# Up-projections of both feed-forward layers as seven half-depth products in place of eight, in two passes over the sequence, with the weight sums made on GpSimd

## The diff under test

Weights w1 and w3 and the normalised activations of the feed-forward layers become float16. The hidden tiles are taken in pairs, 11 to a layer, and a layer runs in two passes q: pass 0 for token blocks 0 and 1 over all pairs, pass 1 for blocks 2 and 3 with the pairs in reverse order. For a pair, two token blocks and two halves of the model dimension (4 chunks), the 2 x 2 x 2 block product is made from seven products of four matmuls each, for w1 and for w3, in place of eight. Products 1, 6, 7 and 4 accumulate in one bank, 5 and 3 in a second, 2 in a third. After products 1, 6 and 7 ScalarE copies the bank to a float32 tile of CT; VectorE adds the banks of products 2, 5 and 3 to those tiles; Silu and the gating multiply then give HID. The activation sums (TS and one freed half of hT) are four float16 subtractions of 128 x 2048 on VectorE for each pass. The weight sums S1 to S4 are four GpSimd operations of 128 x 1024 for each pair. The pairs 0 and 1 of the first layer's pass 0 and pair 0 of the second layer's stay as they were (plain). The weights are loaded in each pass, but the last three pairs of pass 0 stay for pass 1. The down-projection has two PSUM banks where it had three, and shares them with the norms' sums. At the end of the second layer the last token block is no longer handled in two halves of 256 tokens. The centring and a part of the rotary work move from VectorE to ScalarE, and the buffers of the stages in between are placed anew.

```diff
-GROUPS = [6, 6, 5, 5]
-FIRST = [0, 6, 12, 17, 22]
+NP = 11
+PFIRST = ((0, 2, 5, 8, 11), (0, 3, 6, 9, 11))
...
+def plain(which, q, j):
+    return q == 0 and j < (2 if which == 0 else 1)
...
+    def pair(q, j, n):
+        at = j - PFIRST[q][group_of(q, j)]
+        k = spread(n, 4 if at == 2 else 5) + [0]
+        k = [k[0], k[4], k[2], k[3], k[1]]
+        early = (which, q, j) != (0, 0, 2)
+        def it(kind, *what):
+            seq.append((kind, q, j) + what)
+        slot()
+        it("mul", 0, 1)
+        it("mul", 0, 2)
+        it("keep", 0, 1)
+        first = (q, j) == (1, 0)
+        if first:
+            it("mul", 1, 1)
+            it("mul", 1, 2)
+            fill(k[4])
+            k[4] = 0
+        it("mul", 0, 5)
+        if not first:
+            it("mul", 1, 1)
+        it("add", 0, 11)
+        it("keep", 1, 1)
+        it("mul", 0, 6)
+        if not first:
+            it("mul", 1, 2)
+        it("keep", 0, 2)
+        slot()
+        it("silu", 11)
+        it("add", 1, 11)
+        if early:
+            weights(q, j, 1)
+        fill(k[4])
+        slot()
+        it("mul", 0, 7)
+        it("mul", 1, 5)
+        it("mul", 1, 6)
+        it("keep", 0, 3)
+        it("add", 0, 22)
+        it("keep", 1, 2)
+        fill(k[0])
+        slot()
+        if early:
+            weights(q, j, 2)
+        it("mul", 0, 4)
+        it("silu", 21)
+        fill(k[3])
+        slot()
+        it("silu", 22)
+        it("mul", 1, 7)
+        it("mul", 0, 3)
+        it("keep", 1, 3)
+        it("add", 1, 22)
+        if early:
+            weights(q, j, 3)
+        fill(k[2])
+        it("gate", 11)
+        slot()
+        it("add", 0, 12)
+        it("silu", 12)
+        it("mul", 1, 4)
+        it("gate", 22)
+        fill(k[1])
+        slot()
+        it("mul", 1, 3)
+        it("gate", 21)
+        it("add", 1, 12)
+        if early:
+            weights(q, j, 4)
+        it("gate", 12)
+        if not early:
+            for k in range(1, 5):
+                weights(q, j, k)
...
+        for tb in (2, 3):
+            if tb == 3:
+                seq.extend([("A", 0, 0), ("A", 0, 1)])
+            for oc in range(KC):
+                seq.append(("down", 1, 3, tb, oc, 0, TB))
+                if tb == 3 and oc == 1:
+                    nmm(after, 2)
+                if tb == 3 and oc == 4:
+                    seq.extend([("head", 0), ("conv", 0)])
     else:
-        for o in (0, 256):
-            for oc in range(8):
-                down(3, 3, oc, o, 256)
-                if o == 0 and oc == 1:
-                    nsum(after, 2)
-                if o == 0 and oc == 4:
+        for tb in (2, 3):
+            for oc in range(KC):
+                seq.append(("down", 1, 3, tb, oc, 0, TB))
+                if tb == 3 and oc == 3:
                     nmm(after, 2)
-                if o == 0 and oc == 7:
-                    nprod(after, 2, 0)
-                if o == 256 and oc == 1:
-                    nprod(after, 2, 1)
-                if o == 256 and oc == 4:
-                    nmm(after, 3, 0, 256)
-        nprod(after, 3, 0, 0, 256)
-        nprod(after, 3, 1, 0, 256)
-        nmm(after, 3, 256, 256)
-        nprod(after, 3, 0, 256, 256)
-        nprod(after, 3, 1, 256, 256)
+        nprod(after, 2, 0, 4)
+        nmm(after, 3)
+        nprod(after, 2, 4, 4)
+        nprod(after, 3, 0, 8)
...
-    W13 = buf("W13", 96, BF16, 9 * 2048)
-    W2 = buf("W2", 132, BF16, 9 * 1024)
-    STMP = buf("STMP", 162, F32, 3 * TB)
+    HT16 = buf("hT16", 64, F16, NTB * KC * TB)
+    TS = buf("TS", 96, F16, 3 * 2048)
+    W = buf("W", 108, F16, 3 * WSLOT)
+    W2 = buf("W2", 150, BF16, KC * 768)
+    CT = buf("CT", 182, F32, 7 * TB)
...
-    UP, DOWN, NRM = (0, 1, 2, 3), (4, 5, 6), (7,)
+    UP, DOWN, TAIL, NRM = (0, 1, 2, 3), (6, 7), (2, 5, 6, 7), (6, 7)
+    BANK = {1: 0, 6: 0, 7: 0, 4: 0, 2: 1, 5: 2, 3: 2}
...
+        def product(which, q, j, r, k):
+            ta, tb = 2 * q, 2 * q + 1
+            first = "ffn1_norm" if which == 0 else "ffn2_norm"
+            for par in range(2):
+                s = 2 * wplace(q, j) + par
+                pe.wait_ge(w13_in[s], w13_in[s].at(which, *loaded(q, j)))
+            pe.wait_ge(scaled, scaled.at(first, ta, 256 if which == 0 and q == 0 else 0))
+            part = {1: "A11", 2: "A12", 3: "S4", 4: "A22", 5: "S1", 6: "S2", 7: "S3"}[k]
+            if part[0] == "S":
+                pe.wait_ge(wsum, wsum.at(which, *loaded(q, j), int(part[1])))
+            if k >= 4:
+                t = {4: 4, 5: 1, 6: 2, 7: 3}[k]
+                pe.wait_ge(tsum, tsum.at(which, q, t))
+                act = tpart(q, t)
+            else:
+                if k == 3:
+                    pe.wait_ge(scaled, scaled.at(first, tb, 256 if which == 0 and q == 0 else 0))
+                act = (half(ta, 0), half(ta, 1), half(tb, 1))[k - 1]
+            w = wpart(q, j, r, part)
+            name = ("W", which, q, j, r, k)
+            b, bank = open_tile(name, (3 * r + BANK[k],))
+            group(bank[:, :], [(w[:, i, :], act[:, i * TB:(i + 1) * TB]) for i in range(4)], start=k in (1, 2, 5)).then_inc(
+                made[b].sem, made[b].on(name))
...
+        def keep(which, q, j, r, s):
+            free_tile(which, q, j, {1: 11, 2: 12, 3: 22}[s])
+            b, k = tiles[("W", which, q, j, r, {1: 1, 2: 6, 3: 7}[s])]
+            act.wait_ge(made[b], k)
+            act.e.activation(ctile(r, s), banks[b][:, :], AF.Copy).then_inc(taken[b].sem, taken[b].on("W", which, q, j, r, s))
+        def silu(which, q, j, tile):
+            if tile == 21:
+                free_tile(which, q, j, 21)
+                b, k = tiles[("W", which, q, j, 0, 4)]
+                act.wait_ge(made[b], k)
+                act.e.activation(ctile(0, 4), banks[b][:, :], AF.Silu).then_inc(taken[b].sem, taken[b].on("W", which, q, j, 0, 4))
+            else:
+                b, k = tiles[("W", which, q, j, 0, {11: 2, 22: 5, 12: 3}[tile])]
+                act.wait_ge(taken[b], k)
+                c = ctile(0, {11: 1, 12: 2, 22: 3}[tile])
+                act.e.activation(c, c, AF.Silu).then_inc(silu_a.sem, silu_a.on(which, q, j, tile))
...
+        def token_sum(which, q, k):
+            ta, tb = 2 * q, 2 * q + 1
+            first = "ffn1_norm" if which == 0 else "ffn2_norm"
+            o = 256 if which == 0 and q == 0 else 0
+            for t in (ta, tb):
+                dve.wait_ge(scaled, scaled.at(first, t, o))
+            if q:
+                t = tiles[("W", which, 0, NP - 1, 1, {1: 5, 2: 6, 3: 7, 4: 4}[k])]
+                dve.wait_ge(made[t[0]], t[1])
+            elif k == 3:
+                t = tiles[("up", 0, 3, 1, 0, 1) if which == 0 else ("up", 1, 1, 1, 0, 1)]
+                dve.wait_ge(made[t[0]], t[1])
+            elif which == 1 and k == 1:
+                for j in range(4):
+                    dve.wait_ge(px_in[j], px_in[j].at(3, j))
+                t = tiles[("xo", NTB - 1, KC - 1)]
+                dve.wait_ge(made[t[0]], t[1])
+            if k in (2, 4):
+                dve.wait_ge(tsum, tsum.at(which, q, k // 2))
+            if k == 3:
+                dve.wait_ge(tsum, tsum.at(which, q, 1))
+            x, y = {1: (half(tb, 0), half(ta, 0)), 2: (half(tb, 1), tpart(q, 1)), 3: (half(tb, 1), half(tb, 0)),
+                    4: (half(ta, 1), tpart(q, 2))}[k]
+            dve.e.tensor_tensor(tpart(q, k), x, y, ALU.subtract).then_inc(tsum.sem, tsum.on(which, q, k))
...
+        def add_part(which, q, j, r, tile):
+            b, k = tiles[("W", which, q, j, r, {11: 2, 22: 5, 12: 3}[tile])]
+            t = tiles[("W", which, q, j, r, {11: 1, 22: 7, 12: 6}[tile])]
             dve.wait_ge(made[b], k)
-            before = ("down", which, g - 1, tb, oc, 0)
+            dve.wait_ge(taken[t[0]], t[1])
+            c = ctile(r, {11: 1, 12: 2, 22: 3}[tile])
+            dve.e.tensor_tensor(c, banks[b][:, :], c, ALU.add).then_inc(taken[b].sem, taken[b].on("add", which, q, j, r, tile))
+        def gate_hidden(which, q, j, tile):
+            par, tb = tile // 10 - 1, 2 * q + tile % 10 - 1
+            n = NP * q + j
+            if n >= 5:
+                q0, j0 = divmod(n - 5, NP)
+                t = tiles[last_down(which, q0, group_of(q0, j0))]
+                dve.wait_ge(made[t[0]], t[1])
+            to = hid(q, j, par, tb)
+            if tile == 21:
+                t = tiles[("W", which, q, j, 0, 4)]
+                b, k = tiles[("W", which, q, j, 1, 4)]
+                dve.wait_ge(taken[t[0]], t[1])
+                dve.wait_ge(made[b], k)
+                dve.e.tensor_tensor(to, banks[b][:, :], ctile(0, 4), ALU.mult).then_inc(
+                    taken[b].sem, taken[b].on("gate", which, q, j))
+            else:
+                b, k = tiles[("W", which, q, j, 1, {11: 2, 22: 5, 12: 3}[tile])]
+                dve.wait_ge(taken[b], k)
+                dve.wait_ge(silu_a, silu_a.at(which, q, j, tile))
+                s = {11: 1, 12: 2, 22: 3}[tile]
```

(211 more changed lines are left out.)

726 lines of the change are left out of this document (361 added, 365 removed).

## The computation

```python
def swiglu(h, w1, w3, w2):
    return (jax.nn.silu(h @ w1) * (h @ w3)) @ w2          # 1024 -> 2816 (twice) -> 1024

x = x + 0.5 * swiglu(rmsnorm(x, ffn1_norm), ffn1_w1, ffn1_w3, ffn1_w2)
...                                                        # retention || RG-LRU, merged; memory cross-attention
x = x + 0.5 * swiglu(rmsnorm(x, ffn2_norm), ffn2_w1, ffn2_w3, ffn2_w2)
return rmsnorm(x, final_norm)
```

## Where the time went without the edit

| | us |
|---|---|
| median of 3 runs | 1777.3 |
| their range | 1776.35 to 1936.25 |
| profiled execution, its own time | 1778.3 |
| its span on the slowest core | 1776.7 |
| TensorE busy | 1688.3 (95%) |
| VectorE busy | 916.9 (52%) |
| ScalarE busy | 673.6 (38%) |
| GpSimd busy | 272.0 (15%) |
| mean busy share of the DMA engines, 1380 to 1740 us | 22% |
| chain of waits that ended last: TensorE, VectorE, issue, ScalarE | 75%, 11%, 6%, 5% |

### Its profile

How to read it: one execution, slowest core, us unless ns; L and a number is a source line. 1 busy time by engine, 2 the same in 40 slices (tenths; PEclk the granted TensorE clock), 3 DMA queues, 4 the chain that set the end, 5 groups by cost and what they waited for, 6 DMA issues and landing times.

```text
span 1776.7 us, 24441 instructions; the slowest of 8 cores (1769.8 to 1776.7 us)
## 1 busy us (share of the span) xinstructions
PE 1688.3 (95%) x8200; PEld 795.3 (45%) x8200; DVE 916.9 (52%) x1491; ACT 673.6 (38%) x1080; POOL 272.0 (15%) x306
## 2 busy tenths in 40 slices
PE   5899999999998999999998899999999999999996
PEld 3444444554443444444444444443444444444443
DVE  3567554322368665565666443487853323333357
ACT  4431112122446676657676643344431111111134
POOL 1100001110001333233333344200010000000000
PEclk9999999999999999999999999999999999999999
DMA  7815527664456443423223548632260420420014
GB/s 168 183 22 80 113 72 128 99 92 80 108 126 140 67 88 56 92 45 61 47 45 46 135 96 190 182 85 36 42 101 0 72 36 1 71 36 13 6 48 143
DMA packets 84536, 144.52 MB, mean 81 GB/s; under 512 B 30528, under 2 KB 53056, under 8 KB 80704
## 3 DMA queue, kind: packets, MB, share of 16 engines
q0 software_dynamic: 25344, 62.40, 24.4%
q1 hardware_dynamic: 59072, 80.56, 16.5%
HBM read 165.74 MB, written 33.55 MB: 112 GB/s over the span
## 4 chain that ended last, share of the span: by engine, by line
PE 75%; DVE 11%; issue 6%; ACT 5%; DMA 2%; POOL 1%; DVEq 0%; ACTq 0%; SPq 0%; POOLq 0%
PE bank L770 72%; DVE hT L1435 2%; DVE T L1669 1%; DVE T L1668 1%; DVE T L1667 1%; DMA W<-f_w 1%; DVE SQN L1416 1%; DMA X<-x 1%; ACT SQN L1100 1%; DVE X L1578 1%; DVE X L1435 1%; POOL MU L1943 1%; ACT VS L1288 0%; ACT L1228 0%; ACT MU L1271 0%
## 5 line engine op out<-in xcount | busy, mean ns | idle before, releaser
L770 PE MATMUL bank<-hT,W 128*128 128x512 bf16 (+1 forms) x2912 | 634.8, 373 | 8.7 <-DVE hT L1435 3.2
L770 PEld LDWEIGHTS bank<-hT,W 128*128 128x128 bf16 x2912 | 285.3, 98 | 333.0 <-issue 12.6
L770 PE MATMUL bank<-HID,W 128*128 128x512 bf16 (+1 forms) x1448 | 328.5, 374 | 11.5 <-DVE X L1578 10.6
L1569 DVE TENSOR_TENSOR HID<-bank,STMP 128x512 bf16<-128x512 f32 (+1 forms) x182 | 122.1, 673 | 408.5 <-PE bank L770 361.4
L1149 ACT ACTIVATE STMP<-bank 128x512 f32<-128x512 f32 (+1 forms) x182 | 105.3, 581 | 538.0 <-PE bank L770 537.8
L1578 DVE SCALAR_TENSOR_TENSOR X<-bank,X 128x512 f32<-128x512 f32 (+1 forms) x264 | 175.5, 674 | 114.4 <-PE bank L770 111.7
L770 PEld LDWEIGHTS bank<-HID,W 128*128 128x128 bf16 x1448 | 141.1, 98 | 173.8 <-issue 16.7
L1100 ACT ACTIVATE SQN<-X 128x1024 bf16<-128x1024 f32 (+1 forms) x84 | 79.5, 971 | 143.0 <-DVE X L1578 53.8
L770 PE MATMUL bank<-hT,GW 128*128 128x512 bf16 x512 | 119.9, 379 | 10.7 <-DVE T L1669 6.2
L770 PE MATMUL bank<-hT,RW 128*128 128x512 bf16 x512 | 119.3, 379 | 5.0 <-DVE SG L1684 4.7
L770 PE MATMUL bank<-hT,LW 128*128 128x512 bf16 x512 | 116.4, 379 | 4.9 <-DVE hT L1435 2.8
(11 more groups left out here) (186 smaller groups left out, 1786.9 us busy)
## 6 DMA issues: line engine op xcount, KB each, us to landing
W<-f_w POOLq DMA_DIRECT2D x44, 512.0 KB, 7.4
W<-f_w POOLq DMA_DIRECT2D x44, 256.0 KB, 10.2
park<-X SPq DMA_DIRECT2D x4, 2048.0 KB, 11.7
gate_scr<-GU SPq DMA_DIRECT2D x64, 128.0 KB, 3.1
GIN<-gate_scr SPq DMA_DIRECT2D x8, 1024.0 KB, 8.4
X<-park SPq DMA_DIRECT2D x4, 2048.0 KB, 18.6
X<-x SPq DMA_DIRECT2D x7, 1024.0 KB, 12.7
out<-X SPq DMA_DIRECT2D x12, 512.0 KB, 3.7
```

The source lines that it names most:

```text
L770: ins = pe.e.matmul(out, w, m, start=start and i == 0, stop=stop and i == len(pairs) - 1, skip_group_check=True)
L1569: dve.e.tensor_tensor(hid(tb, gm, o, n), banks[b][:, 0:n], s, ALU.mult).then_inc(taken[b].sem, taken[b].on(m, tb))
```

## Measured

The kernel now needs 3.7% more time.

| | before | changed |
|---|---|---|
| the four runs of the changed kernel, us | | 1850.5, 1852.4, 1856.5, 1827.3 |
| median, us | 1777.3 | 1851.4 |
| ratio to before, 95% interval | | 1.037, 1.030 to 1.044 |
| profiled execution's own time / its span on the slowest core | 1778.3 / 1776.7 | 1850.5 / 1848.9 |

Some runs of most kernels here, the one before too, have a die that is much longer at a lower granted clock, and the experiments' times are medians of the other runs. So what the change itself did is about +50 us, where -61 was forecast.

A forecast was written before the change was run, and what follows sets the result against it. The prediction took TensorE to bound the kernel where the change acts: 1777 us less 71 for 328 matmuls removed, plus 10 given back, made 1716 us. It expected between 1698 and 1745 us, with 0.84 on faster by over 2%.

The forecast's parts named there:

- -61 was forecast: Whole kernel: 1777 us less 71 for matmuls removed, plus 10 given back, to 1716 us.
- TensorE bounds the layers: Second feed-forward layer: waits are one unbroken TensorE piece, 1831 matmuls in 395.2 us, 0.216 us each.
- 328 matmuls go, 71 us less: Feed-forward layers: 41 of 44 blocks go from 64 matmuls to 56, saving 71 us.
- What is added lies off the path, block by block: Changed blocks: TensorE 19 us; VectorE about 11, ScalarE 6, GpSimd about 14, so added work fits beside TensorE.
- the fullest helper: GpSimd in a changed block: four sums at most 2.5 us each, some seven issues at 0.55 us.
- About 6 us for entries and norms: Layers' first changed blocks lack down-projections between products; ScalarE's norms and tables delay shared-bank copies: about 6 us lost.
- About 4 us for the last token block normalised whole: Last token block: normalised whole instead of in halves, giving back about 4 us.
- The strongest way to the other side: Changed blocks: three shared banks cost 2 us each, 82 us in all, about 1798 us; slower overall given 0.05.
- 10 was said: Sum of what is given back: about 6 us at entries and norms, about 4 for the last block.

## Afterwards

### Why the prediction was wrong

**The main cause of the measured outcome is that the weight sums were made on GpSimd: they cost 63 us.** With the same sums made on VectorE the kernel took 1763.8 us, with no sums at all 1764.0 us, with them on GpSimd 1827.3 us. While GpSimd makes a sum (2.28 us), VectorE's operations that take all operands from SBUF are held up: gating multiplies took 2.31 us beside a sum and 0.68 without one, and multiplies of 128 x 2 up to 2.95 us instead of 0.16. Operations with a PSUM operand took 0.69 us either way. The change brought both sides of this at once: 140 sums, and gating multiplies and token sums that now read SBUF alone; the norms, which did so before, met the sums too. VectorE was busy 120 us longer for the same instructions, TensorE stood for it at the entries and norms of the layers, and around such stops its clock fell to half. In the second layer without the sums TensorE stood 10 us instead of 34 on the same core, and the clock was 1.00 instead of 0.97; the layer took 432 us instead of 469.

Point by point:

- *TensorE bounds the layers, and a matmul taken out is worth 0.216 us as long as the others keep up.* The condition was right, and it is what failed. The pace held where TensorE did not stand.
- *328 matmuls go, 71 us less.* They went. With two passes in both kernels and no sums on GpSimd, seven products took 45.3 us less than eight (1764.0 against 1809.3 us), 26 in the second layer and 21 in the first, less 3 in the stages between. TensorE stood 14 us longer in the two layers than with eight products; the rest of the missing 26 was not taken apart.
- *What is added lies off the path, block by block: GpSimd has about 14 of the 19 us, the fullest helper, but the sums are made one block ahead.* This is the step that failed. GpSimd's own durations were right (2.28 us for a sum where at most 2.5 was said; the issues are 188 in 44 blocks, four or five to a block and not seven) and the sums were in time: TensorE waited for a sum 2.7 us in all. But the step added up each engine's time as if the engines did not touch. It priced all ten of VectorE's operations at 0.69 us, from rows in which one operand came from PSUM and GpSimd did nothing beside them; three of the ten have no operand in PSUM, and took 1.03 us on average. The sums, counted as nothing, cost 63 us.
- *About 6 us for entries and norms.* The first layer, in two passes with its side work placed anew but with all eight products and no sums, took 23 us more than before: two new waits of 7.6 and 7.3 us in the moved memory projections account for 15 of these on the core that was read, and the half clock around TensorE's stops took up to 13.7 us more there, against none before. Too small by about 17 us. That the x blocks, stores and weights meet in the transfer queues was not looked at: with the sums on VectorE one store of 512 KB took 27 us to land behind them, where the three others of its kind took 4 to 5, and issuing it earlier brought 4 us.
- *About 4 us for the last token block normalised whole.* Right: 5 to 6 us (9.6 before, 14.8 to 15.4 after).
- *The strongest way to the other side: 2 us a block, since the seven products wait on engines that work in order, 1798 us.* The outcome fell on this side. The waits were on VectorE and ScalarE, as it said, but the three banks were not their main cause: without GpSimd's sums the kernel stood at 0.992 of before, and the chains can account for no more than the 26 us that are missing from the saving.

The sum as measured, by kernels that differ in one of the things: 1777.9 us before; +31.4 for two passes, new places of the side work and the whole last block, where 10 was said; -45.3 for seven products, where 71 was said; +63.3 for the sums on GpSimd, where nothing was said; 1827.3 us. The largest of the three misses is the last.

### What to carry to other kernels

An engine with free time is no free place for work if that work holds up the engine on whose order the critical one depends: before work goes to GpSimd, look at which of VectorE's operations beside it have no operand in PSUM, and price each that meets it at up to its own time plus one whole GpSimd instruction (here 0.68 and 2.28 us; 2.31 was measured on average). Work that is short on VectorE (0.68 us for a sum that takes GpSimd 2.28) can be cheaper on the busier engine. And when TensorE is nearly full, count each stop of a few microseconds higher than its length, since the half clock around it is part of the price: with sums added to the old second layer 6 us of standing became 13.

### What the runs showed of the hardware

- GpSimd holds up VectorE whatever the size of VectorE's operation: 16 multiplies of 128 x 2 took 8.85 us beside four sums; at the 0.16 us that one takes alone they would have taken 2.6.
- TensorE's granted clock went to half of full speed (1.2 instead of 2.4 GHz) seven times in the second layer of the changed kernel on core 4, during or right after stops of 1.5 to 4.8 us; other stops there, of 1.5, 2.1 and 2.5 us, had no half clock. Over that layer 13.7 us of full-speed time were lost so, against none before. The Trainium skill, "TensorE: Matmul & The Clock Gate", Part 1, says that the clock is gated by how busy TensorE has been. The trace agrees in kind: in the kernel before, where TensorE stood 9 us in that layer and not 34, its clock is 1.00, though it has two stops there, of 2.1 and 3.0 us, near the end.
- In the profiled execution of the changed kernel cores 2 and 3 took some 20 to 30 us more than the others (1848.9 and 1843.7 us against 1821.5 on core 4). The stretch 386 to 546 us on core 2, and then on core 0 of the same die:

```profile
386.00:546.00 160.00, 157.12 (x656) 72.12 (x666) 70.81 (x107) 48.27 (x84) 73.13 (x71) 0.81 0.68 110
```

```profile
386.00:546.00 160.00, 156.15 (x777) 75.86 (x775) 84.56 (x123) 58.50 (x101) 77.08 (x76) 0.99 0.69 119
```

TensorE was busy 157 of the 160 us on core 2 and did 656 recorded matmuls where core 0 did 777, at a clock of 0.81 against 0.99: this is not the half clock after a stop. What sets it off on two cores of a die was not tested; the profiled executions of the experiments do not have it.
